# Recurrence layer of a two-block network: the order of its steps on three engines laid out anew

**Profiler page.** One profiled execution on the slowest core, in us unless ns is written; L12 is line 12 of the kernel. 1 busy time (PEld: TensorE's weight loads), 2 busy tenths in 40 slices (PEclk: granted clock), 3 DMA queues, 4 the chain that ended last, 5 costly groups with the idle time before them and its releaser, 6 DMA issues.

```text
span 1048.5 us, 22982 instructions
## 1 busy us (share of the span) xinstructions
PE 1018.7 (97%) x10004; PEld 966.5 (92%) x10004; DVE 733.7 (70%) x1194; ACT 563.0 (54%) x858; POOL 0.9 (0%) x7
## 2 busy tenths in 40 slices
PE   7999999999999999998999999999999999999996
PEld 6898889999999999987789999999989799999996
DVE  3898667899976668887566665676857765655654
ACT  4357374755656568654257444454667655444541
POOL 0000000000000000000000000000000000000000
PEclk8999999999999999999999999999999999999999
DMA  9968464566645644231105555456324445554551
GB/s 347 389 253 316 176 253 167 188 225 250 225 153 187 215 192 162 83 122 43 44 2 180 190 193 200 139 194 231 102 76 148 168 147 193 176 194 164 179 182 41
DMA packets 31236, 185.82 MB, mean 177 GB/s; under 512 B 3472, under 2 KB 4768, under 8 KB 13984
## 3 DMA queue, kind: packets, MB, share of 16 engines
q1 hardware_dynamic: 31136, 184.36, 49.3%
HBM read 183.29 MB, written 1.05 MB: 176 GB/s over the span
## 4 chain that ended last, share of the span: by engine, by line
PE 88%; DVE 5%; ACT 2%; DMA 2%; issue 2%; SPq 1%; DVEq 0%; ACTq 0%
PE banks L383 48%; PE banks L1391 17%; PE banks L348 4%; PE banks L380 2%; PE banks L660 2%; DMA land<-in_mkv_a 1%; DVE wlo L328 1%; PE banks L1933 1%; PE banks L1575 1%; PE banks L595 1%; ACT whi L313 1%; PE banks L1923 1%; PE banks L663 1%; PE banks L1939 1%; DMA raw<-in_w_in 1%
## 5 line engine op out<-in xcount | busy, mean ns | idle before, releaser
L328 DVE TENSOR_TENSOR wlo<-raw,whi 128x2048 fp32r<-128x2048 f32 (+3 forms) x163 | 323.1, 1983 | 159.1 <-ACT whi L313 158.6
L313 ACT ACTIVATE whi<-raw 128x2048 fp32r<-128x2048 f32 (+3 forms) x163 | 270.8, 1664 | 94.9 <-PE banks L1391 71.9
L383 PE MATMUL banks<-h_lo,whi 128*128 128x256 f32 x1376 | 174.6, 278 | 0.1
L383 PE MATMUL banks<-h_hi,whi 128*128 128x256 f32 x1360 | 174.0, 280 | 0.1
L383 PE MATMUL banks<-h_hi,wlo 128*128 128x256 f32 x1376 | 173.9, 278 | 0.0
L383 PEld LDWEIGHTS banks<-h_lo,whi 128*128 128x128 f32 x1376 | 163.8, 187 | 2.8 <-issue 2.3
L383 PEld LDWEIGHTS banks<-h_hi,whi 128*128 128x128 f32 x1360 | 162.6, 187 | 3.7 <-issue 2.7
L383 PEld LDWEIGHTS banks<-h_hi,wlo 128*128 128x128 f32 x1376 | 164.0, 187 | 1.9 <-issue 1.5
L1417 ACT ACTIVATE u<-u 128x256 f32<-128x256 f32 x44 | 18.4, 418 | 125.0 <-DVE u L1471 125.0
L1391 PE MATMUL banks<-m_lo,whi 128*128 128x256 f32 x528 | 72.8, 276 | 0.0
L1391 PE MATMUL banks<-m_hi,whi 128*128 128x256 f32 x528 | 72.5, 276 | 0.0
(11 more groups left out here) (463 smaller groups left out, 1420.2 us busy)
## 6 DMA issues: line engine op xcount, KB each, us to landing
raw<-in_ada SPq DMA_DIRECT2D x24, 1024.0 KB, 6.7
raw<-in_w_up SPq DMA_DIRECT2D x22, 1024.0 KB, 4.8
raw<-in_a_gu SPq DMA_DIRECT2D x22, 1024.0 KB, 4.8
raw<-in_b_gu SPq DMA_DIRECT2D x22, 1024.0 KB, 4.9
raw<-in_w_in SPq DMA_DIRECT2D x12, 1024.0 KB, 6.9
raw<-in_w_down SPq DMA_DIRECT2D x16, 704.0 KB, 4.1
raw<-in_a_in SPq DMA_DIRECT2D x11, 1024.0 KB, 5.4
raw<-in_a_down SPq DMA_DIRECT2D x16, 704.0 KB, 4.1
```

The costliest lines, as they stand in the source:

```text
L313: act.activation(hi_s[k % NSPLIT][:, 0:w], raw[n % NRAW][:, 0:w], ACT.Copy).then_inc(*hi_made.tick(k))
L328: dve.tensor_tensor(lo_s[s][:, 0:w], raw[n % NRAW][:, 0:w], hi_s[s][:, 0:w].bitcast(F), SUB).then_inc(*lo_made.tick(k))
L383: i_ = pe.matmul(b[0:m, j * T:(j + 1) * T], a[:, kt * step + j * m:kt * step + j * m + m], x[:, kt, :], start=st, stop=sp)
```

**Timings so far.**

| what | us |
|---|---|
| median of 3 runs (1048.97 to 1051.6) | 1049.8 |
| the profiled execution: its time | 1050.33 |
| its span, first to last instruction | 1048.5 |
| PE / DVE / ACT busy | 1018.7 / 733.7 / 563.0 |
| TensorE clock granted, mean share of full speed | 0.993 |

**Task.**

```python
h = rms_norm_2(x, a_norm1_g[i])
proj = h @ a_w_in[i]                       # 1024 x 2816, the "a_in" weights
p_tm = p_tm + (token_shift(p_tm) - p_tm) * a_shift_mu[i]
r, k, v, d_lo, a_lo, g_lo = jnp.split(p_tm, RWKV_SPLITS, axis=-1)
...
def step(state, inp):                      # 12 heads of 64
    r_t, w_t, k_t, v_t, a_t, b_t = inp
    sa = einsum('bhvk,bhk->bhv', state, a_t)
    state = state * w_t + sa[..., None] * b_t + v_t[..., None] * k_t
    return state, einsum('bhvk,bhk->bhv', state, r_t)
...
y = head_group_norm(y, ...) + bonus;  y_mix = y * gate
m = memory_attention(q_mem, mem_n, a_mem_kv[i])
x = x + concatenate([y_mix, m]) @ a_w_out[i]   # the "a_out" weights
```

**Modification.** Only the three lists are reordered; no step is added, taken away or altered, so every engine runs the same instructions. In the chunk stage the pieces of a_in stand elsewhere between the steps of group 0 (for instance one between `C1` and `C2` and one between `C2` and `C3`, where none and none but `front` stood). In the tail group 2 follows group 1 at another distance. On DVE `split(12)` and `split(13)` move out of the tail to behind `mix(1)` and `mem(3, "normed")`; `split(10)` moves behind `split(11)`. On ACT `split(3)` moves behind `lora()`. The order of the `out` pieces changes. Core of the diff:

```diff
@@ pe_a, chunk stage
             back(0, "b0")
+            run(7, 1)
+            back(0, "c0")
+            back(0, "a1")
             run(6, 1)
-            back(0, "c0")
+            back(0, "b1")
...
             back(0, "C1")
+            run(9, 1)
             back(0, "C2")
-            front(2, "sq")
-            run(9, 1)
+            run(10, 1)
             back(0, "C3")
...
@@ pe_a, tail
             back(1, "GC")
+            back(2, "TA")
             back(1, "e")
-            back(2, "TA")
             back(1, "a0")
             back(2, "TB")
+            back(1, "b0")
             back(2, "GA")
-            back(1, "b0")
-            back(2, "GB")
-            back(2, "GC")
             back(1, "c0")
             back(1, "a1")
-            back(2, "e")
+            back(2, "GB")
             back(1, "b1")
-            back(2, "a0")
+            back(2, "GC")
             back(1, "a2")
             back(1, "c1")
+            back(2, "e")
+            back(2, "a0")
+            back(1, "b2")
             back(2, "b0")
...
@@ pe_a, end (order of the pieces after back(2, "N0"))
-out 0, 1, 2, 0, 2, 0, 0, 1, 1, 2, 2, 1
+out 0, 1, 0, 1, 2, 2, 0, 0, 1, 2, 1, 2
@@ act_a
             root2()
-            split(3)
             part(0)
             lora()
+            split(3)
             front(0, "up")
...
@@ dve_a
             split(11)
             back(0, "N0")
+            split(10)
...
             back(1, "GC")
-            split(12)
+            front(2, "bonus")
             back(1, "a0")
...
             back(2, "a4")
-            split(13)
-            back(2, "b4")
             back(1, "C1")
+            back(2, "b4")
...
             mix(0)
             mem(2, "maxima")
             mix(1)
+            split(12)
+            mix(3)
+            mix(2)
             mem(3, "maxima")
-            mem(2, "normed")
             back(2, "N0")
+            mem(2, "normed")
             mem(3, "normed")
-            mix(3)
-            mix(2)
+            split(13)
             back(2, "N1")
```

More of the change, by code:

```diff
@@ L2236, in pe_a @@
             run(1, 1)
+            run(2, 1)
             run(1, 1)
[L2238 to L2239 removed]
             front(0, "up")
[L2241 to L2243 removed]
             run(3, 1)
@@ L2247, in pe_a @@
             run(2, 1)
+            run(1, 1)
+            run(1, 1)
+            front(2, "up")
+            run(2, 1)
             run(3, 1)
+            run(2, 1)
+            run(4, 1)
             run(3, 1)
-            front(2, "up")
             run(4, 1)
-            run(5, 1)
             run(3, 1)
@@ L2258, in pe_a @@
             run(5, 1)
+            run(5, 1)
+            run(5, 1)
+            run(5, 1)
             run(4, 1)
             run(4, 1)
[L2261 to L2264, removed]
             back(0, "TA")
@@ L2271, in pe_a @@
             back(0, "GB")
-            front(0, "rk")
             run(6, 1)
             back(0, "GC")
+            front(0, "rk")
             run(6, 1)
@@ L2281, in pe_a @@
             back(0, "b0")
+            run(7, 1)
+            back(0, "c0")
+            back(0, "a1")
             run(6, 1)
-            back(0, "c0")
+            back(0, "b1")
+            run(6, 1)
+            back(0, "a2")
             run(7, 1)
[L2285 to L2289, removed]
             back(0, "c1")
             run(7, 1)
+            front(1, "sq")
+            run(8, 1)
+            back(0, "b2")
             run(7, 1)
-            back(0, "b2")
-            run(8, 1)
             back(0, "a3")
             back(0, "c2")
-            run(8, 1)
-            front(1, "sq")
+            run(7, 1)
             run(8, 1)
@@ L2301, in pe_a @@
             run(8, 1)
+            back(0, "a4")
             run(8, 1)
-            back(0, "a4")
             back(0, "c3")
-            run(8, 1)
             back(0, "X1")
             back(0, "b4")
-            front(1, "rk")
-            run(10, 1)
+            run(8, 1)
             back(0, "G")
             back(0, "P")
-            run(9, 1)
+            front(1, "rk")
+            run(8, 1)
             back(0, "X3")
@@ L2405, in pe_a @@
             out(0, 1)
+            out(1, 1)
+            out(0, 1)
             mem(2, "turn")
+            back(2, "N1")
             out(1, 1)
             mem(3, "turn")
-            back(2, "N1")
             out(2, 1)
@@ L2417, in pe_a @@
             out(1, 1)
+            out(2, 1)
             out(1, 1)
             out(2, 1)
-            out(2, 1)
-            out(1, 1)
         def act_a(act):
@@ L2460, in act_a @@
             root2()
-            split(3)
             part(0)
             lora()
+            split(3)
             front(0, "up")
+            front(1, "up")
+            split(4)
             part(1)
-            split(4)
-            front(1, "up")
+            front(2, "up")
+            part(2)
             split(5)
-            part(2)
+            front(0, "kk")
             front(0, "ka")
-            front(0, "kk")
-            front(2, "up")
             front(0, "grow")
+            front(0, "norm")
             part(3)
-            front(0, "norm")
             front(0, "fall")
+            front(2, "grow")
             split(6)
-            front(1, "grow")
             part(4)
@@ L2613, in dve_a @@
             shift(1)
-            split(3)
+            front(2, "cum")
             scale(2)
@@ L2618, in dve_a @@
             split(5)
+            scale(3)
             front(0, "k0")
-            scale(3)
             front(0, "lg")
+            front(0, "kn")
             shift(3)
-            front(1, "cum")
-            front(0, "kn")
             front(0, "rk")
+            front(0, "kt")
             front(0, "bt")
-            front(0, "kt")
             front(0, "at")
+            front(0, "rt")
             scale(4)
+            shift(4)
             split(6)
-            front(0, "rt")
-            shift(4)
+            scale(5)
             back(0, "GA")
@@ L2636, in dve_a @@
             back(0, "D")
-            scale(5)
+            shift(5)
+            split(7)
             back(0, "a0")
-            split(7)
             back(0, "b0")
+            front(1, "cum")
+            back(0, "a1")
+            back(0, "b1")
             front(0, "bonus")
-            front(2, "cum")
-            shift(5)
-            back(0, "a1")
+            front(1, "lg")
+            front(1, "k0")
             scale(6)
-            back(0, "b1")
             back(0, "a2")
@@ L2649, in dve_a @@
             back(0, "b2")
+            front(1, "kn")
+            back(0, "a3")
+            split(9)
+            back(0, "b3")
             shift(6)
[L2651 to L2658, removed]
             back(0, "a4")
             front(1, "rk")
+            scale(7)
+            back(0, "b4")
+            front(1, "bt")
+            front(2, "lg")
@@ L2661, in dve_a @@
+            shift(7)
+            front(1, "rt")
+            back(0, "G")
+            front(1, "at")
             scale(8)
-            front(1, "kt")
-            back(0, "b4")
+            back(0, "X3")
+            back(0, "X4")
             shift(8)
[L2665 to L2668, removed]
+            back(0, "C1")
             front(2, "k0")
-            back(0, "X4")
+            back(0, "C2")
             front(1, "bonus")
-            back(0, "C1")
@@ L2673, in dve_a @@
-            front(1, "bt")
-            back(0, "C2")
-            front(2, "lg")
             split(11)
             back(0, "N0")
+            split(10)
+            front(1, "kt")
+            back(0, "N1")
             front(2, "kn")
-            front(1, "at")
             front(2, "rk")
             front(2, "bt")
-            front(2, "rt")
-            back(0, "N1")
+            front(2, "kt")
             scale(9)
             front(2, "at")
-            shift(9)
-            front(2, "kt")
@@ L2688, in dve_a @@
-            front(2, "bonus")
+            front(2, "rt")
             back(1, "GA")
             back(1, "D")
+            shift(9)
+            scale(10)
             back(1, "GB")
-            scale(10)
             back(1, "GC")
-            split(12)
+            front(2, "bonus")
             back(1, "a0")
+            back(1, "b0")
             back(2, "GA")
-            back(1, "b0")
+            back(1, "a1")
             back(2, "D")
+            back(1, "b1")
             back(2, "GB")
-            back(1, "a1")
```

168 lines of the change are left out of this document (82 added, 86 removed).

**Predicted.** PE's own work bounds the chunk stage; the tail loses time to program-packet holes, slow clock and round trips. 1050.33 - 3.65 - 1.40 - 0.3 + 0.5 = 1045.5, less 0.53 for the profiled execution: 1045.0; range 1041 to 1050.5.

**After the run.** The kernel now needs 0.58% less time.

| what | before | after |
|---|---|---|
| median of 4 runs each, us | 1049.38 (1048.65 to 1051.6) | 1044.8 (1043.36 to 1045.53) |
| the profiled execution: time / span | 1050.33 / 1048.5 | 1045.29 / 1043.5 |
| PE / DVE / ACT busy | 1018.7 / 733.7 / 563.0 | 1016.6 / 733.5 / 562.0 |

The ratio is 0.9942 with a 95% interval of 0.9923 to 0.9962: faster by 4.6 us of the medians, where 1045.0 was forecast.

The account below looks back on a forecast made before the run.

Parts of the forecast that it names:

- signs of being right: Listed: no in-step "issue" piece over 0.5 us, clock 1.00, tail about 40 us, a_gu load behind first mixes, chunk-stage PE busy.
- Holes: Tail: PE's stops at program packet ends go with the loads; 3.65 us gained, bounds 0 and 4.25.
- the clock: Tail: without the longest idle stretch of PE the clock stays at 1.00; 1.40 us gained, bounds 0 and 1.40.
- The two splits' own time on DVE: Tail: DVE's 2 x 2.28 us leave it; the forecast gave a gain only for the loads they set free.
- The order of the two groups: Tail: round trips of about 2.1 us left as they are; bounds 2.1 won, 3.0 lost.
- The chunk stage: 0.3 us won where PE waited for DVE behind C1 and C2, 0.5 lost on late hi and thinner cover.
- The end: Pieces of out: lo of chunk 12 written 0.6 us before PE needs it; cost 0, else 2.28 or 4.56.
- Rival (1): Tail: holes tied to the program's packets, not the loads, so they stay; 1050.0 us, chance 0.18.
- Rival (2): Chunk stage: group 0's round trips are bared, PE waits for DVE masks; slower, 1052.5 to 1053 us, chance 0.12.
- rival (3): Tail: round trips covered too, running at the pace of its packets; 2.7 us more, 1042.3, chance 0.10.

Follow-up runs that it names:

- transposes twice: Changed kernel with the transposes of steps e and c0 to c3 of groups 1 and 2 done twice; time ratio to before 0.9963.
- splits back: Changed kernel with split(12) and split(13) of DVE put back into the tail, and so their two loads too; time ratio to before 1.0015.
- one load in the tail: Changed kernel with only the load of a_gu's chunk 0 held until group 1's a0 is masked; time ratio to before 0.9977.
- splits back, loads later: Changed kernel with DVE's two splits back in the tail, but SP holding the loads they free until the first mix; time ratio to before 0.9979.
- pieces later: Changed kernel with the last two a_in pieces moved behind group 1's first steps and group 2's transposes behind them; time ratio to before 0.9984.
- old tail, new chunk stage: Changed kernel's order up to group 1's GC, the old order from there on; time ratio to before 0.9987.

**Why the prediction was right.**

The time came out at 1044.8 against 1045.0, the tail at 39.90 us against "about 40.0", the clock at 1.00 in all slices. But the size was right by luck: two of its terms were wrong, one against the other. And one of the prediction's own signs of being right, no "issue" piece over 0.5 us inside a step, did not come: 1.12 us are left in `X1`.

- *Holes, 3.65 gained, and the clock, 1.40.* The mechanism is shown: with the loads held and nothing else changed, the hole of 2.98 us and the slow clock are away, and with one load put in a hole comes back at the same packet. The size was too large: together 3.04 to 3.40 us, not 5.05. Of the three holes the second has no need of a load (0.34 to 1.12 us in all runs without one beside it, bar the one with transposes twice; before, its packet was moved ahead of the load), and masks that came in time while PE stood are late once it does not.
- *The two splits' own time on DVE: no term at all.* I took them out of the tail only as what sets a load free. In the new order they would stand in front of a mask that PE wants at once (a wait of 1.63 us), and cost 1.92 us. With the terms as measured, -3.04 - 1.92 + 0.18, the sum is the same; but these hold for one way of taking the change apart, since in the old order PE did not wait behind the first split.
- *The order of the two groups, 0.* With the chunk stage, it is +0.18 (splits back) or 181.80 to 182.34 = +0.54 (loads held): not told from none, and taken with the splits in place. The old order with its loads held and the new one with the splits out differ by 181.80 - 180.42 = 1.38, for order and splits together.
- *The chunk stage, +0.2 net.* To `GC`'s first matmul it measured 102.1 to 102.5 in all kernels that leave it whole, whichever the order: 0. The piece behind `C1` does hide its wait, and group 0's round trips stay covered.
- *The end, 0.* `lo` of chunk 12 is ready 0.4 us before its piece (0.6 forecast), and the pieces of `out` run through.

Rival (1), that the holes stay, holds for the one in `X1` alone. Of the rules that spoke for it, the one from the Trainium skill, "DMA: Bandwidth & Descriptors", section "Queues, rings and completion order" (a DMA engine takes its queues in turn, packet by packet), does not tell when the program's packet comes: behind a 1 MB load it was moved 2.6 to 4.1 us after PE entered the packet before, in place of 0 to 1.2. The Trainium skill, "Runtime: NRT & Kernel Launch", section "Instruction fetch mechanics", has a block's crossing mostly hidden. The traces agree for the chunk stage, where no stop stands at a packet's end; in the changed kernel's tail two of ten packet ends show one, 0.19 and 1.12 us. Rival (2) is refuted by the chunk stage's length, rival (3) by 1044.8; the new tail with the old chunk stage came nearest to it (layer 6.1 us shorter in its one profile), but not in its time (1044.66).

Open is what sets the last 3 us of idle time in the tail. That some of it is the program's pace is seen in the stops at packet ends without any load; that removing one other wait would bring nothing is not shown, since executions differ by as much. Why a load puts a packet off is open too; the runs show only that it does.

**What to carry to other kernels.**

An "issue" hole inside a run of like matmuls, at a fixed count of instructions, was here the program not yet there: look for a load issued a few us earlier (the stop in `X1` had none), and move what sets it free, or the load itself, into a stretch of large matmuls. Price an instruction that leaves a latency chain twice, once by what it releases and once by its own time in front of the next hand-over on its engine, in the order in which it will stand; and check such a sum by two kernels that each take away one of them, since a total that is right does not show that its terms are.

**What was not expected of the hardware.**

- Where the tail begins, a packet of PE's program (16 KB, some 253 matmuls and weight loads) was moved 0 to 1.2 us after PE had entered the one before it, and at the tail's other packets with no load beside them from 0.4 us before that to 2.0 us after. PE could go on 2.2 to 2.9 us after the move began wherever it stood waiting; the shortest packet of each run's tail took 3.1 to 3.5 us. A 1 MB load on another queue put the move off to 2.6 to 4.1 us.
- The clock fell to half for 3.41 us after a stop of 2.98 us (before) and after stops of 1.63 and 1.84 us some 6 us apart (splits back), and not after one of 1.68 us (one load in the tail), of 1.63 us (splits back, loads later), of 1.48 us (pieces later), or of 0.98 and 1.36 us (old tail, new chunk stage).
